# Another order of the three side branches in the second block of a two-block hybrid layer

**Trace summary.** One profiled execution on the slowest core, in us unless ns is written; L12 is line 12 of the kernel. 1 busy time (PEld: TensorE's weight loads), 2 busy tenths in 40 slices (PEclk: granted clock), 3 DMA queues, 4 the chain that ended last, 5 costly groups with the idle time before them and its releaser, 6 DMA issues.

```text
span 1855.9 us, 22528 instructions
## 1 busy us (share of the span) xinstructions
PE 1725.7 (93%) x8485; PEld 1153.0 (62%) x8485; DVE 1026.3 (55%) x1774; ACT 657.5 (35%) x1166; POOL 98.2 (5%) x100
## 2 busy tenths in 40 slices
PE   7999999999999989999999899989698988988887
PEld 6887777777788877777787455555553433433232
DVE  5988655455679885655576997744623122222213
ACT  5544555444456445554454221222311111111111
POOL 1000000000000000000000500300001000000001
PEclk9999999999999999999999999999899999998999
DMA  7544544435555444443555344324199999999997
GB/s 250 160 153 121 157 114 127 123 103 165 161 177 167 133 144 136 125 125 108 157 171 184 116 130 148 103 79 123 63 423 374 384 420 420 421 419 420 419 421 319
DMA packets 131466, 392.63 MB, mean 212 GB/s; under 512 B 15532, under 2 KB 17344, under 8 KB 106784
## 3 DMA queue, kind: packets, MB, share of 16 engines
q1 hardware_dynamic: 126752, 386.65, 59.1%
q0 software_dynamic: 4608, 4.56, 0.8%
HBM read 387.74 MB, written 10.17 MB: 214 GB/s over the span
## 4 chain that ended last, share of the span: by engine, by line
PE 66%; DVE 14%; DMA 12%; ACT 4%; issue 3%; SPq 1%; POOL 0%; DVEq 0%; ACTq 0%; POOLq 0%
PE bank L711 11%; PE bank L713 11%; PE bank L712 11%; PE bank L1166 9%; PE bank L766 6%; PE bank L1183 4%; DMA w_raw<-in_w_up 3%; DVE w_lo L1273 3%; DMA w_raw<-in_w_gate 2%; DMA y_all<-in_w_gate 2%; DMA r<-in_w_gate 2%; DVE r L1273 2%; DVE r L1279 2%; PE bank L842 2%; PE bank L679 2%
## 5 line engine op out<-in xcount | busy, mean ns | idle before, releaser
L1273 DVE TENSOR_TENSOR w_lo<-w_raw,w_hi 128x1024 fp32r<-128x1024 f32 x282 | 339.9, 1217 | 233.4 <-ACT w_hi L2281 232.6
L2281 ACT CAST w_hi<-w_raw 128x1024 fp32r<-128x1024 f32 x282 | 294.0, 1047 | 183.8 <-PE bank L713 165.8
L711 PE MATMUL bank<-w_hi,h_hi 128*128 128x512 f32 x800 | 327.2, 409 | 14.7 <-DVE w_lo L1273 14.7
L713 PE MATMUL bank<-w_hi,h_lo 128*128 128x512 f32 x800 | 315.9, 395 | 0.0
L712 PE MATMUL bank<-w_lo,h_hi 128*128 128x512 f32 x800 | 315.5, 394 | 0.0
L711 PEld LDWEIGHTS bank<-w_hi,h_hi 128*128 128x128 f32 x800 | 152.5, 191 | 51.3 <-issue 15.4
L713 PEld LDWEIGHTS bank<-w_hi,h_lo 128*128 128x128 f32 x800 | 152.4, 191 | 34.0
L712 PEld LDWEIGHTS bank<-w_lo,h_hi 128*128 128x128 f32 x800 | 152.6, 191 | 29.1
L766 PE MATMUL bank<-w_raw,h_all 128*128 128x512 f32 (+1 forms) x320 | 140.1, 591 | 1.1 <-DVE h_all L1273 1.1
L2455 ACT ACTIVATE r<-bank,small 128x256 f32<-128x256 f32 (+1 forms) x152 | 63.8, 424 | 210.2 <-DVE small L1276 210.2
L2141 DVE TENSOR_REDUCE gate_t<-bank 128x128 f32<-128x512 f32 (+1 forms) x30 | 20.8, 692 | 192.8 <-PE bank L1148 192.8
(11 more groups left out here) (365 smaller groups left out, 2474.6 us busy)
## 6 DMA issues: line engine op xcount, KB each, us to landing
w_raw<-in_w_in SPq DMA_DIRECT2D x236, 512.0 KB, 3.7
w_raw<-in_w_proj SPq DMA_DIRECT2D x48, 512.0 KB, 3.7
r<-in_w_gate SPq DMA_DIRECT2D x24, 1024.0 KB, 27.0
r<-in_w_up SPq DMA_DIRECT2D x24, 1024.0 KB, 26.4
r<-in_w_down SPq DMA_DIRECT2D x22, 1024.0 KB, 24.4
spare<-in_w_down SPq DMA_DIRECT2D x16, 1024.0 KB, 26.7
spare<-in_w_up SPq DMA_DIRECT2D x16, 1024.0 KB, 26.6
spare<-in_w_gate SPq DMA_DIRECT2D x13, 1024.0 KB, 26.8
```

What stands on the lines that cost most here:

```text
L711: e.matmul(out_, sh, mh, start=first, stop=False, skip_group_check=shared)
L713: return e.matmul(out_, sl, mh, start=False, stop=last, skip_group_check=shared)
L1273: o.did(v.tensor_tensor(out_, a, b, op), sem, value)
L2281: a.copy(halves(n)[0], raw_of(n)).then_inc(w_hi, 1)
```

**Old kernel.**

| | before |
|---|---|
| median of 3 | 1855.85 us (1855.53 to 1858.06) |
| profiled execution, its own time | 1858.06 us |
| span of the profiled execution | 1855.9 us |
| PE / DVE / ACT / POOL busy, share of the span | 93% / 55% / 35% / 5% |
| chain that ended last | PE 66%, DVE 14%, DMA 12%, ACT 4%, issue 3% |
| granted clock of TensorE, mean | 0.972 |
| 1000 to 1050 us (kmv's end, split, u) | PE busy 43.13 of 50, DVE 42.06 |
| 1050 to 1150 us (first half of the braid) | PE busy 98.99 of 100, DVE 86.92 |
| 1150 to 1275 us (second half of the braid) | PE busy 113.84 of 125, DVE 68.32 |
| PEclk at 1040 to 1050, 1205 to 1215, 1245 to 1250 us | 0.65 and 0.67, 0.87 and 0.79, 0.66 |

**Reference program.**

```python
def hybrid_layer(x, mem, positions, ...):            # the second block, one layer
    h = rms_norm_2(x, g_mix)
    proj = h @ w_in
    u_ssm, q, k, v, qi, ki, wi, qm, gates = jnp.split(proj, offs, axis=-1)
    ...
    km, vm = jnp.split(rms_norm_2(mem, g_mem) @ w_mem_kv, 2, axis=-1)
    y_ssm = s5_branch(u_ssm, lam_re, lam_im, log_dt, b_re, b_im, c_re, c_im, d_skip, w_glu)
    y_dsa = dsa_branch(q, k, v, qi, ki, wi, positions)
    y_mem = memory_branch(qm, km, vm)
    g_s, g_d, g_m = jnp.split(jax.nn.sigmoid(gates), N_BRANCHES, axis=-1)
    merged = g_s * (y_ssm @ w_up_ssm) + g_d * (y_dsa @ w_up_dsa) + g_m * (y_mem @ w_up_mem)
    x = x + merged @ w_out
    x = x + hier_moe(rms_norm_2(x, g_ffn), ...)
    return x

def s5_branch(...):                                   # S
    ...
    bu = jnp.einsum('bsgh,gph->bsgp', uf.astype(jnp.complex64), b_bar)
    a = jnp.broadcast_to(lam_bar, (1, seq) + lam_bar.shape)
    _, states = lax.associative_scan(_ssm_combine, (a, bu), axis=1)
    ...
    y = jax.nn.gelu(y.reshape(bsz, seq, SSM_WIDTH))
    y = y * jax.nn.sigmoid(y @ w_glu.astype(F32))

def memory_branch(qm, km, vm):                        # M
    s = jnp.einsum('bshd,bmhd->bhsm', qm.astype(F32), km.astype(F32)) * (MEM_HEAD_DIM ** -0.5)
    p = jax.nn.softmax(s, axis=-1)
    o = jnp.einsum('bhsm,bmhd->bshd', p, vm.astype(F32))
```

**Modification.** It does six things. BRAID gets another order with the same 40 pieces and two steps fewer. In M, VectorE, ScalarE and TensorE each lose one step boundary, so that VectorE's statistics and the root behind them are one step. In S, the boundary between the gelu, its product with w_glu and the last gate moves on each engine. The score banks of M are four (4, 5, 2, 3) where they were two (4, 5), and the two banks of the w_glu product come from the ring 4, 5, 6 and no longer from 2, 3. On VectorE the sums and the rounding of table half 0 come before the split h, and its difference after it. On ScalarE the whole of table half 1 is done inside u, between the copies of u's two tiles of tokens, where it was spread over steps of S in the braid.

```diff
--- before.py
+++ after.py
@@ -84,9 +84,9 @@
 BRIDGE = [6, 3, 2, 1]
 
 
-BRAID = [("S", 3), ("S", 3), ("S", 2), ("S", 0), ("C", 5), ("C", 0), ("S", 1), ("C", 0), ("C", 7), ("S", 1), ("C", 1), ("C", 1), ("C", 1),
-         ("S", 1), ("C", 0), ("C", 1), ("M", 1), ("C", 0), ("C", 1), ("S", 1), ("M", 1), ("C", 1), ("C", 1), ("C", 0), ("M", 1), ("S", 1),
-         ("M", 2), ("S", 0), ("M", 1), ("S", 0), ("M", 1), ("S", 0), ("M", 1), ("M", 0), ("M", 0)]
+BRAID = [("S", 3), ("S", 3), ("S", 2), ("S", 0), ("C", 5), ("C", 0), ("S", 1), ("C", 0), ("C", 7), ("S", 1), ("C", 1), ("C", 1), ("C", 0),
+         ("S", 2), ("C", 0), ("C", 1), ("M", 2), ("C", 0), ("C", 1), ("S", 2), ("C", 0), ("C", 1), ("C", 0), ("M", 1), ("S", 1),
+         ("M", 1), ("S", 0), ("M", 1), ("M", 1), ("M", 1), ("S", 0), ("M", 1), ("M", 0)]
 
 
 UNITS, UNITS_DSA, UNITS_MEM = ([(t, h) for t in range(T) for h in range(0, n, 2)] for n in (HEADS, 8, 4))
@@ -1020,7 +1020,6 @@
 
             def memory():
                 yield
-                yield
                 e.wait_ge(heads_ready, 2)
                 transposes(("qTm",), blocks_of(qm3, 4))
                 transposes(("kTm",), blocks_of(kmv[:, :, 0:CH], 4))
@@ -1030,7 +1029,7 @@
                 def products(h, t, dst, alone):
                     return e.matmul(dst, qT_m[:, h, t * P:(t + 1) * P], kT_m[:, h, :], start=True, stop=alone)
                 yield from attention("mem", UNITS_MEM, 4, 128, lambda t: S, products, (), lambda h, b: kmv[:, b, CH + h * 128:CH + (h + 1) * 128],
-                                     [R[9][:, 0:CH], R[9][:, CH:2 * CH]], [R[9][:, 2 * CH:3 * CH], R[9][:, 3 * CH:4 * CH]])
+                                     [R[9][:, 0:CH], R[9][:, CH:2 * CH]], [R[9][:, 2 * CH:3 * CH], R[9][:, 3 * CH:4 * CH]], Banks([4, 5, 2, 3]))
 
             def ssm():
                 await_drained((("u2", 0), 1))
@@ -1070,12 +1069,11 @@
                 e.wait_ge(in_glu, 16)
                 w = R[0][:, :].rearrange("p (k n) -> p k n", k=4)
                 for k in range(0, 4, 2):
-                    b, bank = take(ssm_banks, ("glu", k))
+                    b, bank = take(work, ("glu", k))
                     for j in range(2):
                         for kk in range(4):
                             done = e.matmul(bank[:, j * S:(j + 1) * S], w[:, kk, (k + j) * P:(k + j + 1) * P], ysT[:, kk, :], start=(kk == 0), stop=(kk == 3))
                     done.then_inc(full[b], 1)
-                yield
                 yield
 
             def turn_quarter(q):
@@ -1745,6 +1743,11 @@
 
             def table(half):
 
+                table_sums(half)
+                table_turns(half)
+
+            def table_sums(half):
+
                 a16, b1 = (by_k(R[8][:, 0:512], 2 * ST)[:, i * ST + 8 * half:i * ST + 8 * half + 8, :] for i in range(2))
                 turn, whole = (R[i + half][:, :] for i in (2, 0))
                 for i in range(2):
@@ -1755,6 +1758,10 @@
                 for i in range(2):
                     ts(whole[:, i * D:(i + 1) * D], turn[:, i * D:(i + 1) * D], ROUND, None, ADD)
                 o.prev()
+
+            def table_turns(half):
+
+                turn, whole = (R[i + half][:, :] for i in (2, 0))
                 for i in range(2):
                     cols = slice(i * D, (i + 1) * D)
                     stt(turn[:, cols], whole[:, cols], ROUND, turn[:, cols], SUB, SUB, turns_made)
@@ -2237,9 +2242,10 @@
             normalize(x3, normed2)
             feed(n_piece[0] + AHEAD + 4)
             turns()
+            table_sums(0)
             run(dense(e2["kmv"]))
             do_split(e2["h"])
-            table(0)
+            table_turns(0)
             table(1)
             run(dense(e2["u"]))
             causal()
@@ -2553,12 +2556,10 @@
             def ssm():
                 copy_blocks(("uT",), uT, 4)
                 yield
-                yield from table(1)
-                yield from idle(5)
+                yield from idle(8)
                 g1 = gelu_tmp
                 a.wait_ge(gelu_in, 1)
                 a.activation(g1, g1, ACT.Tanh, scale=0.5 * 2.0 * (2.0 / np.pi) ** 0.5).then_inc(gelu_tanh, 1)
-                yield
                 yield
                 for k in (0, 2):
                     b, bank = await_full(("glu", k))
@@ -2690,7 +2691,7 @@
             run(dense(e2["kmv"]))
             run(table(0))
             do_split(e2["h"])
-            run(dense(e2["u"]))
+            weave(dense(e2["u"]), table(1), n_pieces(e2["u"]), [2], 2)
             braid(dense(e2["side"]), S=ssm(), C=sparse(), M=memory())
             run(dense(e2["state"]))
             weave(dense(e2["last"]), bridge(), n_pieces(e2["last"]), BRIDGE)
@@ -2896,7 +2896,7 @@
                 load_b(k)
                 load_c(k)
             run(dense(e2["u"]))
-            braid(dense(e2["side"]), S=ssm(), C=idle(14), M=idle(9))
+            braid(dense(e2["side"]), S=ssm(), C=idle(14), M=idle(8))
             run(dense(e2["state"]))
             def bridge():
                 s.wait_ge(states_ready, 4)
```

**Forecast.** TensorE was taken to bound the stretch, with VectorE close behind. Plus 6.4 us in the head, minus about 7 in the braid, gave no change that counts: 1855.5 us, 8 times in 10 between 1848 and 1863.

**After the run.** New time over old: 1.0085, so slower.

The changed kernel takes 1874.16 us (median of 5, 1871.84 to 1874.21). The kernel before, timed beside it, takes 1856.13 us. The ratio is 1.0085, with a 95% interval of 1.0067 to 1.0102: slower by 0.85%, a small loss but clear of the noise. The spans of the two profiled executions, 1855.9 and 1871.2 us, differ by 15.3 us.

The account below looks back on a forecast made before the run.

Parts of the forecast that it names:

- the gain in the braid: From u's transposes to the state products: TensorE's waits in the second half are won back, braid near 7 us shorter.
- TensorE bounds the stretch, and a delay ahead of it is carried through: From 1050 to 1150 us TensorE is busy nearly all the time, so a delay ahead of the braid passes through it.
- the loss ahead of the braid: Head: split ends about 4.1 us later, ScalarE waits for table half 1, u is drained and uT starts 6.4 us later.
- the 1042.7 forecast: Head, VectorE: table half 1 ready at 1042.7, from 1045.2 minus 2.5 of idle time, with its work otherwise the same.
- the products with w_glu come three pieces later, so their wait should go: Second half of the braid: TensorE's 2.7 us wait goes, with the slow clock behind it perhaps 5 us together.
- more pieces behind S steps: In the braid: more pieces standing behind S steps should save about 2 us.
- the root of M in one long step: First step of M: the root, with 4.68 us of waiting for ScalarE, may hold the next C step some 4 us.
- The old wait behind the root: Second half of the braid: TensorE's wait of 3.6 us behind the root of M goes too.
- The clock: Behind the w_glu wait of 2.7 us: the slow clock goes with that wait, perhaps 5 us together.

**Why the prediction was wrong.**

The prediction was 1855.5 us, no change that counts, out of a loss of 6.4 us ahead of the braid and a gain of about 7 us in it. Measured were 1874.16 us, 18 us above the kernel before (15.3 us by the spans of the two traces) and outside the range of 1848 to 1863 us. The step that failed is the gain in the braid, the stretch in which the steps of S, C and M stand between 40 pieces: it was put at 7 us shorter, and the braid became 13.5 us longer. Six variants show where this comes from: with the kernel before and the changed one, eight kernels were traced, each once.

**The main cause.** The new order of the steps and pieces in the braid, with its new step boundaries and banks, makes the braid 13.5 us longer. With this alone (both halves of the table made where they were before) the kernel took 1867.64 us, ratio 1.0058, and the braid was 239.4 us long, as in the changed kernel, against 225.9. With only the table's work moved, the braid kept its length (226.3 us) and the kernel took 1861.6 us, ratio 1.0019. The two intervals, 1.0039 to 1.0076 and 1.0003 to 1.0035, do not overlap. Of the 13.5 us, 6.4 are idle time of TensorE and 7.1 are longer busy time for the same 752 matmuls, at a mean granted clock of 0.94 in place of 0.97.

**Right: TensorE bounds the stretch, and a delay ahead of it is carried through.** With the table's work alone moved, the braid began 3.0 us later than in the trace of the kernel before, kept its length, and the span was 3.5 us longer.

**Sign right, size wrong: the loss ahead of the braid.** 6.4 us were forecast and 3.0 measured, in when u is drained. Of the 3.0 us, 0.6 came from ahead of the split. From the first transposes of the split to those of u it took 22.3 and 21.7 us in the two kernels with the table's work in its old place, and 24.0 to 25.2 us in the six with it moved, 2.8 us more by the means. The forecast took it that VectorE's moved operations keep their durations, and they do not. Behind the split, the sums and the rounding of table half 0 took 6.7 us (6.1 in the other kernel that has them there), while GpSimd was scaling the state weights beside them; ahead of it they took 3.7 us in all six, as GpSimd began only later:
```profile
1024.29 1.04 POOL L2736 TENSOR_TENSOR bias<-spare_y_lo,small 128x512 f32<-128x512 f32 x1 [12.41 <-DMA spare_y_lo<-in_c_im]
1025.30 2.06 POOL L2737 TENSOR_TENSOR bias<-spare_y_lo,small 128x512 f32<-128x512 f32 x1
```
Table half 1 was thus ready at 1039.3 us, and not at the 1042.7 forecast. The Trainium skill, page "SBUF — State Buffer", section "SBUF: two separate sides", says that GpSimd and VectorE, where VectorE runs in a two-port mode or reads two SBUF inputs, share one pair of SBUF ports, and that one holds it for a whole instruction while the other waits. The trace agrees that they slow each other: two 128x1024 scalar operations took 1.29 us without GpSimd and 2.87 beside it, and GpSimd's second product in the rows above took 2.06 us, and 1.04 us at 1170.89 us, when VectorE stood still. That one of them is blocked for a whole instruction is not something these rows show.

**Wrong: "the products with w_glu come three pieces later, so their wait should go".** Their wait stayed at 2.7 us to the tenth, in the changed kernel and in all six variants. The count was off too: the list has three pieces between the gelu's step and theirs where it had one, two more, and in the whole they stand behind 39 of the 40 pieces, where they stood behind 38. The pieces were put between for TensorE, but VectorE and ScalarE walk the same list. These are ScalarE's tanh for the gelu and VectorE's product that follows it in the changed kernel:
```profile
1248.87 1.06 ACT L2562 ACTIVATE spare<-spare 128x1024 f32<-128x1024 f32 x1 [6.26 <-DVE spare L1271]
```
```profile
1269.73 0.69 DVE L1277 SCALAR_TENSOR_TENSOR merged<-scratch,bank 128x512 f32<-128x512 f32 x1 [2.75 <-PE bank L766]
1270.33 0.69 DVE L1274 TENSOR_SCALAR spare<-spare 128x1024 f32<-128x1024 f32 x1
1271.05 1.23 DVE L1271 TENSOR_TENSOR spare<-spare,spare 128x1024 f32<-128x1024 f32 x1
```
The tanh was ready at 1249.9 us. VectorE made the product only at 1271.05, two operations behind the merge of the last piece before the step, and TensorE went on at 1272.33. In the kernel before it is the same picture, and TensorE goes on at 1246.32:
```profile
1245.04 1.23 DVE L1273 TENSOR_TENSOR spare<-spare,spare 128x1024 f32<-128x1024 f32 x1
```
VectorE's operations for the w_glu product stand in the same step as TensorE's product, so the two meet there wherever that step is put. More pieces ahead of a step can hide a wait only where the producer's work stands in an earlier step than the consumer's; no kernel here had VectorE's operations in an earlier step.

**Missed: the step of the gelu blocks ScalarE.** ScalarE waits 6.26 us for VectorE ahead of that tanh, and what follows in its program waits too. In the kernel before it waited even longer there,
```profile
1241.76 1.06 ACT L2560 ACTIVATE spare<-spare 128x1024 f32<-128x1024 f32 x1 [11.01 <-DVE spare L1273]
```
but there it stopped TensorE for no time, as the turned rows for its next piece, at 1240.0 us, had been copied before the tanh. In the new order the copies of the turned y_dsa are behind it, and TensorE, which needs them for the next piece, stops for 5.1 us, with a slow clock after (0.52 in one slice of 5 us). The end of the braid, from the last outputs of S to the state products, so costs 6.0 us more: it takes 43.5 us, or 40.1 without the one piece of 3.4 us that was moved into it, where the kernel before takes 34.2. With that end put back (order, step boundaries and banks) it took 34.2 us again, and the whole braid was 3.8 us shorter. With only one piece moved ahead of the gelu's step the wait went from the copies to the next transposes of M (4.2 us), and the end took 40.1 us, so nothing was won. What counts is thus whether TensorE needs anything soon that ScalarE has behind its blocked tanh, and not which result it is.

**Missed: a piece taken away ahead of an S step.** The forecast counted more pieces behind S steps as a saving of 2 us. One of them was taken from ahead of its S step, where it covered VectorE. Without it TensorE waited 3.3 us for a bank that VectorE still read. With the piece put back the braid was 3.7 us shorter, but idle time was the same: the next wait, behind the root of M, grew from 3.7 to 7.1 us. The 4.3 us that fell were busy time: TensorE worked for 18.1 us of the braid at its lower clock, in place of 26.6, and half of the difference is 4.3 us.

**Size right, effect on the time not shown: the root of M in one long step.** Some 4 us of waiting were forecast at the C step behind it, and 3.7 are there. The old wait behind the root, 3.6 us, was to go and fell to 1.4. With the root in its own step the wait was 4.2 us at a later place and the kernel took 1871.38 us, ratio 1.0070 against 1.0085, with overlapping intervals (1.0047 to 1.0094 and 1.0067 to 1.0102).

**The clock.** The sum gave the clock a part only as a gain. In fact more stops gave more stretches at 1.2 in place of 2.4 GHz, and they cost as much as the added idle time itself: 7.1 us busy against 6.4 idle. Added up over slices of 0.5 us, TensorE had the lower clock for 12.5 us of the braid before, in three stretches, and for 30.6 us in six stretches in the changed kernel; it was at work in 11.7 and 26.6 us of them. Even waits of 1.4 us, ended at 1177.8 and 1221.2 us, had such a stretch behind them. The wait of 2.7 us ahead of the w_glu products, on the other hand, had one in the kernel before and none in the changed one. The idle time does not give the price: with the end of the braid put back TensorE was idle for only 14.5 us and yet busy for 221.1 us. The page "TensorE: Matmul & The Clock Gate" of the Trainium skill, section "What's actually happening", says that the clock follows how busy TensorE has been; the trace agrees, with 0.65 and 0.67 around and behind the wait of 3.3 us and 0.52 and 0.80 behind that of 5.1 us.

**What stays open.** Three of the four parts that were undone one at a time shorten the braid by 3.7, 3.8 and 2.5 us, 10.0 of 13.5; the fourth, the one piece moved ahead of the gelu's step, made it 1.0 us longer. They are not independent, as the waits that move show, and the four score banks of M were put back only together with the end of the braid. They weren't tried by themselves. The part ahead of the end was 2.1 us longer when the end was put back, by busy time at a lower clock; why the clock was lower there isn't settled.

**What to carry to other kernels.**

Where several engines walk one static interleaving, a list entry moves the work of all of them: before a wait is counted as hidden, look up in which step each engine makes and takes the thing. For every step where one engine waits inside its own program (here ScalarE for VectorE, before the tanh), list what is behind it in that program and who needs it. A wait inside an engine is harmless as long as no other engine soon needs what stands behind it. And price a wait of TensorE with the slow clock that follows it: look at how long TensorE works at the low clock, and not only at the sum of its waits.

**What the runs showed of the hardware.**

Busy time is no measure of work done. The same matmuls of the braid took between 213.0 and 221.1 us in the eight kernels (before, changed, six variants). Busy time times granted clock, added up over slices of 0.5 us, is 206.7 to 207.2 us in all eight, so the clock accounts for nearly the whole difference. Two kernels with nearly equal idle time (19.3 and 19.9 us) differ by 4.3 us in busy time, as more of the low clock fell into the waits of the second. And VectorE's operations from SBUF to SBUF are not of fixed length: the same four operations on 128x1024 took 3.7 us alone and 6.1 to 6.7 us beside GpSimd.
